# Weights of a hybrid decoder layer stored block by block, one contiguous run for each partition

### What does this kernel compute?

```python
def mixer_layer(x, S0, h0, buf, norm_g, w_in, w_a2, ...):
    hn = rmsnorm(x, norm_g)
    proj = hn @ w_in                                  # 1024 x 4888
    q, k, v, g, a_lr, z, xbc, dt_raw, gate_a, gate_b = split(proj, PROJ_SIZES)
    log_a = log_sigmoid(a_lr @ w_a2 + b_a2) / 16
    o, S_new = gla_recurrence(q * dk ** -0.5, k, v, log_a, S0)      # in chunks
    o = rmsnorm(o, gla_norm_g) * silu(g)
    xbc_c, buf_new = causal_conv(xbc, buf, conv_w, conv_b)          # width 4
    xs, Bm, Cm = split(silu(xbc_c))
    dt = softplus(dt_raw + dt_bias)
    y, h_new = ssd_recurrence(xs, dt, -exp(a_log), Bm, Cm, h0)      # in chunks
    y = rmsnorm((y + d_skip * xs) * silu(z), ssd_norm_g)
    merged = sigmoid(gate_a) * (o @ w_br_gla) + sigmoid(gate_b) * (y @ w_br_ssd)
    return x + merged @ w_out, S_new, h_new, buf_new                # then a final rmsnorm
```

### Which lines change?

In memory, each weight matrix is rearranged on the host so that a partition's data are contiguous: for `w_in`, block after block, with a block's 8 row blocks side by side in the partition. The buffer on the chip has the same order, so each block's load is one run per partition on both sides. Keys and queries become one block of 512 columns. The decay rank's and dt's blocks now come ahead of the 512 convolution columns. The samples' projection of the convolution input is cut at 256 columns, so that each part lies in one block.

```diff
+BLOCKS = [(C_X, C_X + 256), (C_A, C_A + 16), (C_DT, C_DT + 8), (C_X + 256, C_X + 768), (C_Q, C_Q + 512),
+          (C_V, C_V + 512), (C_G, C_G + 512), (C_Z, C_Z + 512),
+          (C_GA, C_GA + 512), (C_GB, C_GB + 512), (C_GA + 512, C_GA + 1024), (C_GB + 512, C_GB + 1024)]
...
-w_in = dr("w_in", [D, IN_DIM])
+w_in = dr("w_in", [128, 8 * IN_DIM])
...
-        w_in_bf = sb("w_in_bf", [128, 8, IN_DIM], BF16)
+        w_in_bf = sb("w_in_bf", [128, 8 * IN_DIM], BF16)
...
-        blocks = [(C_X, C_X + 256), (C_X + 256, C_X + 768), (C_A, C_A + 16), (C_DT, C_DT + 8), (C_K, C_K + 256), (C_Q, C_Q + 256),
-                  ...
+        first = {}
+        for a, b in BLOCKS:
+            first[a] = sum(8 * (d - c) for c, d in BLOCKS[:BLOCKS.index((a, b))])
+        def w_in_cols(kc, c0, n):
+            for a, b in BLOCKS:
+                if a <= c0 and c0 + n <= b:
+                    o = first[a] + kc * (b - a) + c0 - a
+            return w_in_bf[:, o:o + n]
...
-                    i = mm(out, w_in_bf[:, kc, c0:c0 + m], xnT[s % 3][:, kc, :], kc == 0, kc == 7)
+                    i = mm(out, w_in_cols(kc, c0, m), xnT[s % 3][:, kc, :], kc == 0, kc == 7)
...
-                    s_proj("u0", C_X, 512)
+                    s_proj("u0", C_X, 256)
...
-                    s_proj("u1", C_X + 512, 256)
+                    s_proj("u1", C_X + 256, 512)
...
-            src = {"w%d" % c0: (w_in_bf[:, :, c0:c1], w_in_v[:, :, c0:c1]) for c0, c1 in blocks}
-            src["wbrg"] = wbrg[:, :, :], w_brg_d.rearrange("(kc p) c -> p kc c", p=128)
+            src = {"w%d" % a: (w_in_bf[:, first[a]:first[a] + 8 * (b - a)], w_in[:, first[a]:first[a] + 8 * (b - a)]) for a, b in BLOCKS}
+            src["wbrg"] = wbrg[:, :, :], w_brg_d.rearrange("p (kc c) -> p kc c", kc=4)
...
+    rows = lambda w: np.ascontiguousarray(w.reshape(-1, 128, w.shape[1]).transpose(1, 0, 2).reshape(128, -1))
+    "w_in": np.concatenate([rows(w_in[:, a:b]) for a, b in BLOCKS], 1)
```

More of the change, by code:

```diff
@@ L134, in build_program @@
     sgla = dr("sgla", [64, 2, 4096]); sssm = dr("sssm", [32, 4, 4096]); sconv = dr("sconv", [NS, 3, 768])
-    norm_g = dr("norm_g", [D]); w_in = dr("w_in", [D, IN_DIM]); w_a2 = dr("w_a2", [16, 256]); b_a2 = dr("b_a2", [256])
+    norm_g = dr("norm_g", [D]); w_in = dr("w_in", [128, 8 * IN_DIM]); w_a2 = dr("w_a2", [16, 256]); b_a2 = dr("b_a2", [256])
     gla_ng = dr("gla_norm_g", [512]); conv_w = dr("conv_w", [4, 768]); conv_b = dr("conv_b", [768])
     dt_bias = dr("dt_bias", [8]); a_log = dr("a_log", [8]); d_skip = dr("d_skip", [8]); ssd_ng = dr("ssd_norm_g", [512])
-    w_brg_d = dr("w_br_gla", [512, D]); w_brs_d = dr("w_br_ssd", [512, D]); w_out_d = dr("w_out", [D, D]); fng = dr("final_norm_g", [D])
+    w_brg_d = dr("w_br_gla", [128, 4 * D]); w_brs_d = dr("w_br_ssd", [128, 4 * D]); w_out_d = dr("w_out", [128, 8 * D]); fng = dr("final_norm_g", [D])
     yp = dr("yp", [T, D], "ExternalOutput"); ys_o = dr("ys", [NS, D], "ExternalOutput")
@@ L247, in build_program @@
         k_expA = sig("k_expA", keys=[(0,)])
-        blocks = [(C_X, C_X + 256), (C_X + 256, C_X + 768), (C_A, C_A + 16), (C_DT, C_DT + 8), (C_K, C_K + 256), (C_Q, C_Q + 256),
-                  (C_V, C_V + 512), (C_G, C_G + 512), (C_Z, C_Z + 512),
-                  (C_GA, C_GA + 512), (C_GB, C_GB + 512), (C_GA + 512, C_GA + 1024), (C_GB + 512, C_GB + 1024)]
-        wname = ["w%d" % c0 for c0, _ in blocks[:11]] + ["wbrg", "wbrs"] + ["w%d" % c0 for c0, _ in blocks[11:]] + ["wout0", "wout1"]
+        first = {}
[6 more added lines that the diff above has]
+            return w_in_bf[:, o:o + n]
+        wname = ["w%d" % c0 for c0, _ in BLOCKS[:10]] + ["wbrg", "wbrs"] + ["w%d" % c0 for c0, _ in BLOCKS[10:]] + ["wout0", "wout1"]
         wsem = {n: sig("d_" + n, range(1), step=16) for n in wname}
@@ L450, in weight @@
             def weight(c0, c1):
-                for a, b in blocks:
+                for a, b in BLOCKS:
                     if a < c1 and b > c0:
@@ L471, in proj_tok @@
                 for kc in range(8):
-                    i = mm(out, xnT[c // 2 % 3][:, kc, sl], w_in_bf[:, kc, c0:c0 + n], kc == 0, kc == 7)
+                    i = mm(out, xnT[c // 2 % 3][:, kc, sl], w_in_cols(kc, c0, n), kc == 0, kc == 7)
                 return i
@@ L513, in s_proj @@
                 for kc in range(8):
-                    i = mm(b[0:NS, 0:w], xnTs[:, kc, :], w_in_bf[:, kc, c0:c0 + w], kc == 0, kc == 7)
+                    i = mm(b[0:NS, 0:w], xnTs[:, kc, :], w_in_cols(kc, c0, w), kc == 0, kc == 7)
                 i.then_inc(*p_pe.up(name))
@@ L536, in sample @@
                         for kc in range(8):
-                            ins = mm(b[0:NS, o0:o0 + w], xnTs[:, kc, :], w_in_bf[:, kc, c0:c0 + w], kc == 0, kc == 7)
+                            ins = mm(b[0:NS, o0:o0 + w], xnTs[:, kc, :], w_in_cols(kc, c0, w), kc == 0, kc == 7)
                     ins.then_inc(*p_pe.up("ad"))
@@ L551, in sample @@
                         for kc in range(8):
-                            ins = mm(b[:, cc, :], w_in_bf[:, kc, C_X + cc * 128:C_X + (cc + 1) * 128], xnTs[:, kc, :], kc == 0, kc == 7)
+                            ins = mm(b[:, cc, :], w_in_cols(kc, C_X + cc * 128, 128), xnTs[:, kc, :], kc == 0, kc == 7)
                     ins.then_inc(*p_pe.up("xc"))
@@ L982, in sample @@
                     e.wait_ge(*eblc.at(0))
-                    s_copy(u_s[:, 0:512], "u0")
+                    s_copy(u_s[:, 0:256], "u0")
                 elif (p, i) == (0, 5):
-                    s_copy(u_s[:, 512:768], "u1")
+                    s_copy(u_s[:, 256:768], "u1")
                 elif (p, i) == (0, 6):
@@ L1598, in shift @@
                 e.tensor_copy(out=xbc_raw[:, :, 0:3], in_=xbc_raw[:, :, SC:SC + 3]).then_inc(*carry.up(s))
-            w_in_v = w_in.rearrange("(kc p) c -> p kc c", p=128)
             e.memset(ones_f[:], 1.0).then_inc(*k_pool.up("ones_f"))
@@ L1611, in pool_program @@
             e.dma_start(out=wa2[:, :], in_=w_a2).then_inc(*d_wa2.up(0))
-            wov = w_out_d.rearrange("(kc p) c -> p kc c", p=128)
-            src = {"w%d" % c0: (w_in_bf[:, :, c0:c1], w_in_v[:, :, c0:c1]) for c0, c1 in blocks}
-            src["wbrg"] = wbrg[:, :, :], w_brg_d.rearrange("(kc p) c -> p kc c", p=128)
-            src["wbrs"] = wbrs[:, :, :], w_brs_d.rearrange("(kc p) c -> p kc c", p=128)
+            wov = w_out_d.rearrange("p (kc c) -> p kc c", kc=8)
+            src = {"w%d" % a: (w_in_bf[:, first[a]:first[a] + 8 * (b - a)], w_in[:, first[a]:first[a] + 8 * (b - a)]) for a, b in BLOCKS}
+            src["wbrg"] = wbrg[:, :, :], w_brg_d.rearrange("p (kc c) -> p kc c", kc=4)
+            src["wbrs"] = wbrs[:, :, :], w_brs_d.rearrange("p (kc c) -> p kc c", kc=4)
             src["wout0"] = wout[:, 0:4, :], wov[:, 0:4, :]
@@ L1627, in pool_program @@
             x_phase(0)
-            weights(13, 17)
+            weights(13, 16)
             for p in range(NSC):
@@ L1820, in _in_maps @@
     f = lambda a: np.ascontiguousarray(np.asarray(a, dtype=np.float32))
+    rows = lambda w: np.ascontiguousarray(w.reshape(-1, 128, w.shape[1]).transpose(1, 0, 2).reshape(128, -1))
+    w_in = f(inputs["w_in"][0])
     shared = {
-        "norm_g": f(inputs["norm_g"][0]), "w_in": f(inputs["w_in"][0]), "w_a2": f(inputs["w_a2"][0]), "b_a2": f(inputs["b_a2"][0]),
+        "norm_g": f(inputs["norm_g"][0]), "w_in": np.concatenate([rows(w_in[:, a:b]) for a, b in BLOCKS], 1), "w_a2": f(inputs["w_a2"][0]), "b_a2": f(inputs["b_a2"][0]),
         "gla_norm_g": f(inputs["gla_norm_g"][0]), "conv_w": f(inputs["conv_w"][0]), "conv_b": f(inputs["conv_b"][0]),
         "dt_bias": f(inputs["dt_bias"][0]), "a_log": f(inputs["a_log"][0]), "d_skip": f(inputs["d_skip"][0]),
-        "ssd_norm_g": f(inputs["ssd_norm_g"][0]), "w_br_gla": f(inputs["w_br_gla"][0]), "w_br_ssd": f(inputs["w_br_ssd"][0]),
-        "w_out": f(inputs["w_out"][0]), "final_norm_g": f(inputs["final_norm_g"]),
+        "ssd_norm_g": f(inputs["ssd_norm_g"][0]), "w_br_gla": rows(f(inputs["w_br_gla"][0])), "w_br_ssd": rows(f(inputs["w_br_ssd"][0])),
+        "w_out": rows(f(inputs["w_out"][0])), "final_norm_g": f(inputs["final_norm_g"]),
     }
```

### What does the profiler show before the change?

One profiled execution on the slowest core, in us unless ns is written; L12 is line 12 of the kernel. 1 busy time (PEld: TensorE's weight loads), 2 busy tenths in 40 slices (PEclk: granted clock), 3 DMA queues, 4 the chain that ended last, 5 costly groups with the idle time before them and its releaser, 6 DMA issues.

```text
span 644.6 us, 14239 instructions; the slowest of 8 cores (638.8 to 644.6 us)
## 1 busy us (share of the span) xinstructions
PE 548.2 (85%) x4375; PEld 393.3 (61%) x4375; DVE 451.1 (70%) x997; ACT 348.1 (54%) x814; POOL 170.6 (26%) x268
## 2 busy tenths in 40 slices
PE   2629986998699878998799979997999988998994
PEld 1427545776377655677478757776577756673661
DVE  5157764779688987699569976898679957663333
ACT  4466667654746556555745673657565565342221
POOL 7012112532203231042203540335014221231322
PEclk9969995999699998999799989999899989998998
DMA  9999999401204002221213121411120201020401
GB/s 160 175 146 173 158 154 172 106 29 39 85 17 151 24 29 82 96 76 36 67 64 104 49 55 42 152 38 61 35 100 18 83 1 67 2 79 9 132 2 69
DMA packets 30506, 50.50 MB, mean 78 GB/s; under 512 B 5946, under 2 KB 17821, under 8 KB 30432
## 3 DMA queue, kind: packets, MB, share of 16 engines
q0 software_dynamic: 15664, 14.21, 17.4%
q1 hardware_dynamic: 14768, 35.38, 17.3%
HBM read 50.63 MB, written 13.26 MB: 99 GB/s over the span
## 4 chain that ended last, share of the span: by engine, by line
PE 52%; issue 13%; DVE 12%; ACT 10%; DMA 7%; POOL 3%; DVEq 1%; ACTq 0%; POOLq 0%; SPq 0%
PE pb L456 49%; DMA glas<-xn 4%; DMA w_in_bf<-w_in 3%; DVE caccs L1121 3%; DVE yx L1113 2%; DVE yx L1118 1%; DVE og L1121 1%; ACT sqj L797 1%; ACT L797 1%; DVE tg L1121 1%; PE pt L479 1%; POOL mrgT L1565 1%; ACT tg L797 1%; PE pt L610 1%; ACT decay L797 1%
## 5 line engine op out<-in xcount | busy, mean ns | idle before, releaser
L456 PE MATMUL pb<-xnT,w_in_bf 128*128 128x256 bf16 (+1 forms) x1728 | 211.1, 278 | 13.4 <-DMA w_in_bf<-w_in 8.1
L456 PEld LDWEIGHTS pb<-xnT,w_in_bf 128*128 128x128 bf16 (+1 forms) x1728 | 169.7, 99 | 47.7 <-issue 18.4
L456 PE MATMUL pb<-w_in_bf,xnT 128*128 128x512 bf16 (+1 forms) x512 | 96.8, 330 | 9.0 <-ACT tg L797 8.5
L1565 POOL TENSOR_TENSOR mrgT<-tg 128x256 bf16<-128x256 f32 x64 | 49.9, 780 | 137.5 <-DVE tg L1121 137.5
L1121 DVE SCALAR_TENSOR_TENSOR caccs<-xbc_raw,prm,caccs 128x256 f32<-128x256 f32 x144 | 67.9, 534 | 16.3 <-ACT caccs L797 16.1
L456 PE MATMUL pb<-wout,mrgT 128*128 128x512 bf16 x256 | 68.1, 427 | 1.9 <-POOL mrgT L1565 1.8
L456 PEld LDWEIGHTS pb<-w_in_bf,xnT 128*128 128x128 bf16 x512 | 40.3, 98 | 47.1 <-issue 13.4
L797 ACT ACTIVATE tg<-pb 128x512 f32<-128x512 f32 x64 | 38.1, 595 | 55.6 <-PE pb L456 43.3
L1121 DVE SCALAR_TENSOR_TENSOR tg<-tg,pb 128x512 f32<-128x512 f32 x64 | 43.7, 683 | 33.4 <-PE pb L456 27.4
L456 PEld LDWEIGHTS pb<-wout,mrgT 128*128 128x128 bf16 x256 | 26.8, 108 | 39.5 <-issue 18.7
L456 PE MATMUL pb<-ogT,wbrg 128*128 128x256 bf16 x256 | 38.4, 272 | 11.8 <-ACT tg L797 7.3
(11 more groups left out here) (226 smaller groups left out, 1001.7 us busy)
## 6 DMA issues: line engine op xcount, KB each, us to landing
xb<-xp SPq DMA_DIRECT2D x32, 512.0 KB, 5.0
w_in_bf<-w_in POOLq DMA_DIRECT2D x8, 1024.0 KB, 51.6
yp<-xb SPq DMA_DIRECT2D x16, 512.0 KB, 3.0
wout<-w_out POOLq DMA_DIRECT2D x2, 1024.0 KB, 66.1
w_in_bf<-w_in POOLq DMA_DIRECT2D x3, 512.0 KB, 26.8
ebn<-sgla SPq DMA_DIRECT2D x5, 256.0 KB
glas<-ebn SPq DMA_DIRECT2D x5, 256.0 KB
ebn<-sssm SPq DMA_DIRECT2D x5, 256.0 KB
```

The lines of the kernel that those rows point to most:

```text
L456: return e.matmul(out, lhsT=lhsT, rhs=rhs, start=start, stop=stop)
L1565: e.tensor_tensor(out=mrgT[:, i, :], in0=tg[:, 0, :], in1=tg[:, 1, :], op=ALU.add).then_inc(*mrg.up(p - 1, i))
```

### How long did it take before?

| | before |
|---|---|
| median of 3 runs | 645.26 us |
| profiled execution, its time | 646.16 us |
| its span, slowest core | 644.6 us |
| PE busy | 548.2 us (85%) |
| PE's weight loads (PEld) busy | 393.3 us (61%) |
| VectorE / ScalarE / GpSimd busy | 451.1 / 348.1 / 170.6 us |
| moved by DMA | 50.50 MB in 30506 packets |

### What did the forecast say?

The prediction took the start to hang on 20.65 us of weight DMA heading the chain of waits, and PE's projections to bind after start-up. Cutting that by a quarter saves 5 us: 645.3 - 5 = 640, predicted 640.0 us, range 634 to 646.

### Did it help?

Slower: a run takes 1.9% more time than it did.

The changed kernel took 656.93 us (median of four runs, 655.87 to 659.05) against 644.8 us of the kernel before in the same comparison: ratio 1.0189, 95% interval 1.0169 to 1.0209. Its profiled execution took 655.87 us, with a span of 654.3 us on the slowest core.

The account below looks back on a forecast made before the run.

Parts of the forecast that it names:

- a quarter to a third less time: Software queue bringing in the weights at kernel start: fewer, longer packets were to cut its time by this much.
- PE's 8.1 us of waits for weights: PE's weight waits in the first 130 us, 6.4 us in one wait; 8.1 us taken as about what can be had.
- Cutting 20.65 us by a quarter is 5 us; everything behind moves up by it: Start-up: 20.65 us of DMA into the weight buffer heads the chain of waits; shortening it saves 5 us overall.
- The strongest way to the other side: Start-up: large weight packets delay x and parameters, PE's first wait grows 8 us, about 651 us; slower overall had chance 0.08.
- all of PE's stops but those for weights: PE's first 130 us: the other stops, longest 10.6 us, were said to be for ScalarE and VectorE work after the convolution.
- A packet there costs nearly the same whatever it carries: DMA queues: 115 ns for 907 bytes written on the weights' software queue, 121 ns for 2.4 KB on the hardware queue.

### Why was the prediction wrong?

**The main cause.** The kernel became 12.1 us slower (644.8 to 656.9 us) because the change made the weight packets large, and the loads that share the DMA engines with them wait for a turn with each of their own packets. A parameter load of 4 KB, 128 packets of 32 B, that landed 2.2 us behind the one ahead of it now landed 6.6 us behind. Three of these lie in SyncE's queue ahead of x tile 2, the first tile of the second stage; tile 2's norm began 16.9 us later (19.7 to 36.6 us), and ScalarE, which works in program order, left the first stage's convolution waiting for it. With the three small loads made one, the kernel took 646.4 us; with three more of them, 676.4 us. With tile 2's load moved ahead of them it took 645.7 us, and with the same order and buffer but weights in pieces of 4 KB, 643.1 us.

The Trainium skill says that each DMA engine goes round its queues packet by packet, finishing one queue's packet before it turns to the next (DMA: Bandwidth & Descriptors, "Queues, rings and completion order"). These runs agree, at 0.53 to 0.78 us of delay for a 32 B packet on its engine. By that page's "SWDGE vs HWDGE vs iDMA" a packet should preferably hold no more than 4096 B; here the delay was absent with pieces of 4 KB of reads and there with the change's 8 and 16 KB.

**Right: the weights come sooner.** The prediction took the weights' queue to need a quarter to a third less time; it needed 24% less, just under that, and PE's 8.1 us of waits for weights went to none.

**The step that failed: "Cutting 20.65 us by a quarter is 5 us; everything behind moves up by it".** This step lets the whole kernel follow the weights, 645.3 - 5 = 640, and puts at nothing what large weight packets do to the loads of x and of the parameters. The runs showed that term to be the larger one: ScalarE's wait for tile 2 grew from 5.3 to 13.4 us and that for the parameters from 1.8 to 10.8, and the kernel lost 12.1 us. The chain of waits before began with the weights, and the prediction took that for the only thing that held the start. ScalarE's timeline before shows a second one hardly shorter: it waited 5.3 us for tile 2 and could not evict the convolution's first bank before 22.6 us, whatever the weights did. Only the 4.8 us that ScalarE then waited for the second bank hung on the weights. That bound by itself would have left nearly all of the 5 us; what turned the gain into a loss is that the loads of x and of the parameters came later. Where tile 2 came on time, with pieces of 4 KB, the wait for the second bank was 2.9 us and the kernel took 0.9978 of the time before, about 1.4 us less. The chain names what came last; the one that came second has to be looked up before a gain is summed.

**The danger was named, priced at the wrong wait and held unlikely.** The strongest way to the other side was said to be large weight packets that hold up x and the parameters, at 651 us, by growth of PE's first wait for parameters (8.3 us); slower as a whole got a chance of 0.08. (In its sum the prediction put all of PE's stops but those for weights down to ScalarE and VectorE; this one was for a DMA load.) So the mechanism was among the rivals, but its price was not: that wait grew by 2.2 us, to 10.5, and the kernel passed 651 us all the same. The waits that mattered were on ScalarE, for loads that no PE row shows. The number of small packets ahead of tile 2 could be counted, 24 on each engine from the three broadcasts alone; what each costs, 0.53 to 0.78 us, only the runs gave.

**Large packets were counted only as a saving.** "A packet there costs nearly the same whatever it carries" came from averages of 115 and 121 ns, for packets of 0.9 and 2.4 KB. After the change a packet of the weights' queue took on average 13.1% of sixteen times 654.3 us, divided by 2336: 587 ns. At an equal price the 2336 packets would have needed 16.8 us of all sixteen engines; they needed 85.7, and the forecast of a quarter to a third less was not worked out from that price. Fewer packets saved the weights' queue 24%, but each became five times as long, and that the other queue waits for this length fits the 0.53 to 0.78 us that each of its packets was delayed.

**What stays open.** With the weight loads issued 1.8 us apart (0.88 before the change, 0.53 after it) the kernel took 646.3 us, which the earlier arrival of the parameters may explain; a run with large packets and exactly the old spacing was not made, so a smaller share of the quicker issue is not excluded. Nor is it known why pieces of 4 KB cost nothing that can be seen, where a packet of the weights' queue took 199 ns on average (14.5% of sixteen times 639.6 us, divided by 7456). It is not settled whether a small packet waits for one weight packet or more. The first stage's copy of the decay rank came 13.4 us later than before, the last stage's 9.9; what gave the 3.5 us back was not looked into.

### What carries over to other kernels?

In this kernel a bulk load in long contiguous packets was cheap for its own queue (24% less time) and dear for what shared the engines with it at that time; the others paid by their number of packets, not by their bytes (12 KB in 384 packets cost 19.5 us). So before making packets longer, count the packets of the loads that must get through meanwhile: put small parameters into one load, issue what the next stage's first wait needs ahead of them, or keep the bulk's pieces at a size where the runs show no delay (4 KB here). And look at every engine's first waits in the start-up, not just at the chain's first link.

### What did the runs show of the hardware that was not expected?

- Loads of 32 B packets among weight packets of up to 16 KB of reads cost 0.78 us a packet on each engine: 12 KB in three unread loads made the kernel 19.5 us slower.
- The step is steep: with 4 KB pieces tile 2's norm began at 17.8 to 21.0 us, as with 2 KB (17.2 to 21.2); with 8 and 16 KB, at 29.7 to 36.8.
- After the change, even cores had tile 2's norm at 29.7 to 30.0 us and odd ones at 34.7 to 36.8, with spans of 646.5 to 647.0 and 651.3 to 654.3 us; before, all eight lay between 18.7 and 20.8 us. The runs do not say why.
